# Sample attention values with the probabilities stationary in four column groups, and the sample's mLSTM state products gathered ahead of the normaliser's

## The chip, the cores and the metric

The kernel runs on one core of one Trainium2 chip. The metric is the device time in microseconds (us) of one call, as the median of several executions. A core has five engines that run their own instruction streams: TensorE (PE in the profile, with its weight loads listed apart as PEld), VectorE (DVE), ScalarE (ACT), GpSimd (POOL) and SyncE (SP), which here issues DMAs only. They meet at semaphores. SBUF is the on-chip memory, PSUM the small memory that TensorE writes and the others read back.

## The reference, cut to what matters

The program is one inference step of a two-layer decoder. In each layer an RMSNorm and one input projection feed three head groups (mLSTM, retention, sliding-window attention); their outputs are gated, concatenated and projected back to the residual stream. It is done for a prompt (1 x 2048 tokens) and for a sample (8 sequences x 8 new tokens, with states and a window cache of 128 rows). The change touches the sample alone. Of its attention, the values:

```python
    p = jnp.exp(s - m[..., None])
    denom = jnp.sum(p, axis=-1) + jnp.exp(sink - m)
    o = jnp.einsum('bnhgqk,bnkhd->bnqhgd', p / denom[..., None], vb)
    return o.reshape(B, T, A_DIM), k_all[:, -WINDOW:], v_all[:, -WINDOW:]
```

Here 8 query heads share 2 key heads (4 each), so one sequence has 4 heads x 8 tokens = 32 probability rows per key head, over 128 cached keys and 8 new ones. Of the sample's mLSTM, the state and the normaliser:

```python
        C_new = decay[..., None, None] * C + jnp.einsum('bhs,bhsd,bhse->bhde', w_s, kc, vc)
        n_new = decay[..., None] * n + jnp.einsum('bhs,bhsd->bhd', w_s, kc)
```

## The kernel before, in words

Each layer has a prompt part (16 chunks of 128 tokens, with the input projection at L594 and L1084) and an output part. The output part multiplies 17 tiles (16 of the prompt, one of the sample's 64 tokens) by `w_out`, two halves of 512 columns each; a half is 24 matmuls of 128 x 512 in float16 (L1352). VectorE adds each half to the residual (L2360), and TensorE may start half h only when half h-2 has been added, since two PSUM banks alternate.

The sample's whole attention, mLSTM and retention is laid between those halves. Every engine has one generator of steps for it (`on_pe`, `on_act`, `on_dve` in `sample_parts`); `yield v` means that what follows is issued after half v + 5 (`SAMPLE_SHIFT = 5`), with the ScalarE's generator advanced once per tile, so after every second half. The order is thus written by hand: the engines' queues are in program order, and an event such as `o_psum` is a count on one semaphore per engine. In layer 0 TensorE also turns the next layer's weight maxima between halves (L538, L546, one matmul each).

The steps that matter:

- After half 15 (`yield 10`), TensorE multiplies the mLSTM weights by the values (L2762), and then, head by head, makes two state products (L2767: 32 rows of the array x 64 columns, 256 moving columns, one per half of the sequences) and one normaliser product (L2769: 64 x 64, 8 moving columns).
- After half 22 (`yield 17`), it makes the retention products (L2800, L2805) and then the attention values: for each of the 8 sequences `cv` (128 cached keys x 128 columns) stands in the array and 64 columns of transposed probabilities `pT` move (L2815), and then `vnew` (8 new keys x 128 columns) with `pTn` (L2816). The result is the output turned, with head dimensions on the partitions.
- VectorE copies it out in two copies of 64 partitions (L3094, step `yield 18`), and after half 24 (`yield 19`) TensorE transposes the normaliser state (L2821) and the attention output back to tokens (L2825).
- After half 25 VectorE scales and gates (L3111 to L3122), and after half 27 TensorE transposes the mixed result (L2832).

All of these matmuls are in float32, and each stands as two records in the trace (two passes over the array); transposes stand as one.

Of the kernel before, what the change touches and what calls it, by code (L numbers as in the profile page):

```python
# [31 lines left out]
DEC_BATCH, DEC_SEQ, PAST_LEN = 8, 8, 2048  # L32
HD, P = 64, 128
M_HEADS = R_HEADS = 4
A_HEADS, A_KV = 8, 2
# [5 lines left out]
TS = DEC_BATCH * DEC_SEQ  # L41
# [135 lines left out]
def build(nc, A, O):  # L177

    ctx = ExitStack()
    with ctx:  # L180
# [118 lines left out]
        def const(name, rows=P):  # L299
            lo, hi = C128[name]  # L300
            return k128[0:rows, lo:hi]
# [5 lines left out]
        ident = const("ident")  # L307
# [5 lines left out]
        T = [T01[:, 0:512], T01[:, 512:1024]]  # L313
        J = [J01[:, 0:512], J01[:, 512:1024]]
        B = [W03[:, 512 * i:512 * i + 512] for i in range(4)]
# [21 lines left out]
        pT = ST[:, 1024:2048].bitcast(F16).rearrange("p (s h c) -> p s h c", s=2, h=A_HEADS)  # L337
# [7 lines left out]
        kw = vaug_kw_wo[:, 260:516]  # L345
# [62 lines left out]
        class Order:  # L408
# [3 lines left out]
            def __init__(self, name, events):  # L412
# [2 lines left out]
        orders = [  # L415
            Order("sample_pe", ["xT_psum", "keys_psum", "gate_psum", "aqk_psum", "mqk_psum", "scores_psum",
                                "tok_psum", "mS_psum", "rqk_psum", "m_out_psum", "rS_psum", "pT_psum", "r_out_psum", "o_psum",
                                "nback_psum", "oT_psum", "mixT_psum"]),
            Order("sample_act", ["x_rstd", "uT_hi", "gexp", "keys0", "rows_ln", "mqk", "gate_ln", "rows_exp", "gate_first",
                                 "em", "probs", "rqk", "h_rstd", "nback", "mix_scaled", "mixT_hi"]),  # L420
            Order("sample_dve", ["x_var", "u", "uT", "gate_cap", "keys1", "rows_abs", "qA", "kA", "nT", "rows_scan", "rows",
                                 "gate_inverse", "max", "masked", "kw", "wM", "nint", "pnorm", "state_m", "wR", "pT",
                                 "state_r", "o", "h_var", "mix_max", "mixT"]),
            Order("sample_pool", ["rope_done", "kt", "gates", "vx_m", "vx_r"])]
        order_of = {e: o for o in orders for e in o.events}

        def raised(event):

            o = order_of[event]
            assert o.events[o.k % len(o.events)] == event, (event, o.events[o.k % len(o.events)])  # L430
            o.k += 1
            return o.sem

        def seen(event, layer):

            o = order_of[event]
            return o.sem, layer * len(o.events) + o.events.index(event) + 1
# [2134 lines left out]
        def sample_parts(layer):  # L2572
# [3 lines left out]
            def of_w(width, rows=P):  # L2576
                arena[0] += width
                assert arena[0] <= KT * IN_COLS
                return W[0:rows, arena[0] - width:arena[0]]
# [15 lines left out]
            qkM = of_w(4 * TS).rearrange("p (k t) -> p k t", k=4)  # L2595
            qkR = of_w(4 * TS).rearrange("p (k t) -> p k t", k=4)
            pT = of_w(512).rearrange("p (t r) -> p t r", t=4)
            kw = of_w(256, TS)
            kt = of_w(256, TS)
            sc = of_w(4 * (WINDOW + DEC_SEQ)).rearrange("p (t c) -> p t c", t=4)  # L2600
# [75 lines left out]
            def on_pe(pe):  # L2676
# [85 lines left out]
                    nc.tensor.matmul(B[3][0:TS, h * 65:(h + 1) * 65], EM[:, slot(h), :], vaug[:, h, :], start=True, stop=True)  # L2762
                for h in range(M_HEADS):
                    o = 64 * (h % 2)
                    k = kw[:, h * HD:(h + 1) * HD]
                    for g in range(2):
                        nc.tensor.matmul(T[g][o:o + 64, out_halves[h // 2]], k[token_halves[g], :],  # L2767
                                         vx[token_halves[g], h].rearrange("p b e -> p (b e)"), start=True, stop=True)
                    last_mm = nc.tensor.matmul(B[3][o:o + 64, 260 + 8 * (h // 2):268 + 8 * (h // 2)], k,  # L2769
                                               const("own", TS), start=True, stop=True)  # L2770
                last_mm.then_inc(raised("m_out_psum"), 1)
                yield 11

# [35 lines left out]
                last_mm.then_inc(raised("r_out_psum"), 1)  # L2809
                pe.wait_ge(*seen("pT", layer))  # L2810
                pe.wait_ge(S["vnew"], 16 * L1)
                for b in range(DEC_BATCH):
                    g, ts = b % 4, slice(b // 4 * 2, b // 4 * 2 + 2)
                    o = B[2][:, b * TS:(b + 1) * TS]
                    nc.tensor.matmul(o, cv[:, b, :], pT[:, ts, 32 * g:32 * g + 32], start=True, stop=False)  # L2815
                    last_mm = nc.tensor.matmul(o, vnew[:, b, :], pTn[:, ts, 32 * g:32 * g + 32], start=False, stop=True)  # L2816
                last_mm.then_inc(raised("o_psum"), 1)
                yield 19

                for p in range(PAIRS):  # L2820
                    last_mm = nc.tensor.transpose(T[0][0:DEC_BATCH, p * P:(p + 1) * P], nst[:, p, :], ident)  # L2821
                last_mm.then_inc(raised("nback_psum"), 1)
                pe.wait_ge(*seen("o", layer))
                for h in range(4):
                    last_mm = nc.tensor.transpose(T[1][0:TS, h * P:(h + 1) * P], oT[:, h].rearrange("p b t -> p (b t)"), ident)  # L2825
# [9 lines left out]
            def on_act(act):  # L2835
# [52 lines left out]
                for p in range(PAIRS):  # L2888
                    act.dma_start(O["ret_S_s"][layer].rearrange("b h d e -> b (h d) e")[:, P * p:P * p + P, :]
                                  .rearrange("b q e -> q b e"), Sst[:, p]).then_inc(S["stored"], 16)  # L2890
                yield 19
                act.wait_ge(*seen("h_var", layer))
                act_h.begin(act, layer)
                act_h.step(af(hl, hvar, ACT.Ln))
# [47 lines left out]
            def on_dve(dve):  # L2942
# [146 lines left out]
                                                     by_pair(W03[:, 0:1024], p), ALU.mult, ALU.add)  # L3089
                last_op.then_inc(raised("state_r"), 1)  # L3090
                dve.wait_ge(*seen("o_psum", layer))
                for kv in range(A_KV):
                    o = B[2].rearrange("p (b k h t) -> p k h b t", b=DEC_BATCH, k=A_KV, h=4)
                    op = V.tensor_copy(oT[64 * kv:64 * kv + 64], o[64 * kv:64 * kv + 64, kv])  # L3094
                op.then_inc(raised("o"), 1)
                yield 19

                dve.wait_ge(*seen("gates", layer))
# [106 lines left out]
```

## Time and profile before

| | |
|---|---|
| median of 3 runs | 2019.87 us (2018.62 to 2022.43) |
| span of the profiled execution, first to last instruction | 2008.0 us |
| the profiled execution's own time | not recorded apart; the median is 11.9 us over the span |
| TensorE matmuls, busy | 1956.3 us, 97% |
| TensorE weight loads, busy | 1102.6 us, 55% |
| VectorE, busy | 1665.4 us, 83% |
| ScalarE, busy | 902.0 us, 45% |
| mean granted TensorE clock | 0.990 |

The span is the time from the first to the last instruction on the core; what lies around it belongs to the measured time as well. Busy shares are averages over the whole span; the output part of layer 0 lies at about 845 to 1013 us and that of layer 1 at about 1832 to 1998 us. A matmul's duration includes the time in the array's pipeline, so in a dense stretch the distance from one start to the next, not the duration, is what it costs.

### The profile page before, as it was taken

How to read it: one execution, taken by the hardware profiler on the slowest of the kernel's cores; microseconds unless marked ns; L12 is line 12 of the kernel's file. 1: busy time of each engine (PE TensorE's matmuls, PEld its weight loads, DVE VectorE, ACT ScalarE, POOL GpSimd, SP SyncE). 2: the span in 40 equal slices, each digit the busy share in tenths (PEclk: the TensorE clock that was granted, in tenths of full speed). 3: DMA queues.
4: the chain of work that ended last, by engine and by line, in shares of the span. 5: the costliest groups of instructions: out<-in, count | busy, mean ns of one | idle time of the engine just before them, and what ended most of it. 6: DMA issues, size and time to landing. Idle time of an engine off the chain costs nothing.

```text
span 2008.0 us, 37423 instructions
## 1 busy us (share of the span) xinstructions
PE 1956.3 (97%) x13370; PEld 1102.6 (55%) x13370; DVE 1665.4 (83%) x4130; ACT 902.0 (45%) x2370; POOL 305.9 (15%) x288
## 2 busy tenths in 40 slices
PE   6999999999999999999999999999999999999998
PEld 3555555555555555444455555555555555554453
DVE  7888888888888889664478888888888888888756
ACT  7844454444444446231266444444454445452100
POOL 3011111111111111120011111112111111111100
PEclk9999999999999999999999999999999999999989
DMA  9222222222222224995532222222222222558552
GB/s 336 56 41 62 51 50 50 51 66 53 50 50 50 55 58 134 204 264 142 184 135 61 63 60 50 50 50 50 62 55 55 54 50 50 125 131 191 144 134 94
DMA packets 303429, 184.14 MB, mean 92 GB/s; under 512 B 267847, under 2 KB 277000, under 8 KB 303180
## 3 DMA queue, kind: packets, MB, share of 16 engines
q1 hardware_dynamic: 287348, 151.36, 31.0%
q0 software_dynamic: 7424, 29.43, 4.2%
q10 hardware_dynamic: 8568, 2.18, 0.5%
q8 instruction: 54, 0.88, 0.2%
q14 instruction: 35, 0.29, 0.1%
HBM read 85.24 MB, written 41.06 MB: 63 GB/s over the span
## 4 chain that ended last, share of the span: by engine, by line
PE 84%; DVE 10%; ACT 2%; issue 2%; DMA 1%; DVEq 0%; ACTq 0%
PE J L594 52%; PE J L1352 14%; PE W L1024 2%; PE W L1120 2%; PE W L1150 1%; DMA ST<-ST 1%; PE W L1138 1%; PE W L1109 1%; PE J L1084 1%; ACT W L578 1%; PE T L1129 1%; DVE W L585 1%; PE W L1039 1%; PE W L1051 1%; PE W L1044 1%
## 5 line engine op out<-in xcount | busy, mean ns | idle before, releaser
L594 PE MATMUL J<-W,uT_mix 128*128 128x512 f16 (+2 forms) x3072 | 607.9, 355 | 5.6 <-DVE W L585 4.8
L594 PE MATMUL J<-W,x_mix 128*128 128x512 f16 (+2 forms) x3072 | 603.9, 353 | 3.6 <-issue 2.3
L594 PEld LDWEIGHTS J<-W,uT_mix 128*128 128x128 f16 x3072 | 296.0, 99 | 275.8 <-issue 10.3
L594 PEld LDWEIGHTS J<-W,x_mix 128*128 128x128 f16 x3072 | 295.3, 98 | 270.7 <-issue 6.4
L1471 ACT ACTIVATE PB<-J,out_scale 128x512 f32<-128x512 f32 (+2 forms) x224 | 133.2, 595 | 301.3 <-PE J L594 292.3
L1352 PE MATMUL J<-W,EM_qkR_mix 128*128 128x512 f16 x480 | 115.3, 379 | 0.0
L2468 POOL TENSOR_TENSOR ST<-HH,ge 128x512 f32<-128x512 f32 x32 | 41.4, 1294 | 426.5 <-DVE HH L1911 426.5
L2477 POOL TENSOR_TENSOR ST<-ST,ge 128x512 f32<-128x512 f32 x32 | 67.8, 2120 | 230.8 <-DVE ST L1958 230.8
L1352 PE MATMUL J<-W,x_mix 128*128 128x512 f16 x400 | 99.2, 387 | 0.0
L1435 ACT ACTIVATE sc_xr<-sc_xr,small 128x128 f32<-128x128 f32 x256 | 98.5, 386 | 0.0
L1352 PE MATMUL J<-W,uT_mix 128*128 128x512 f16 x400 | 96.9, 381 | 0.0
L1441 ACT ACTIVATE ST<-ST,small 128x1024 f16<-128x1024 f32 x32 | 36.8, 1149 | 127.8 <-DVE small L1974 127.8
L2472 POOL TENSOR_TENSOR ge<-ge,PB 128x512 f32<-128x512 f32 x32 | 40.8, 1274 | 256.9 <-DVE ge L1882 256.9
L1352 PEld LDWEIGHTS J<-W,EM_qkR_mix 128*128 128x128 f16 x480 | 47.0, 98 | 55.5
L1743 ACT ACTIVATE small_o<-small_o 128x1 f32<-128x1 f32 (+1 forms) x17 | 3.4, 203 | 144.6 <-DVE small_o L2381 144.6
L1352 PEld LDWEIGHTS J<-W,x_mix 128*128 128x128 f16 x400 | 40.0, 100 | 48.5 <-issue 4.6
L1880 DVE TENSOR_TENSOR ge<-ge,gr 128x512 f32<-128x512 f32 (+1 forms) x96 | 57.6, 600 | 10.5 <-ACT gr L1408 9.5
L1352 PEld LDWEIGHTS J<-W,uT_mix 128*128 128x128 f16 x400 | 39.4, 98 | 46.5 <-issue 1.1
L1478 ACT ACTIVATE PB<-J 128x512 f16<-128x512 f32 x32 | 19.0, 595 | 100.4 <-PE J L594 100.4
L1882 DVE SCALAR_TENSOR_TENSOR ge<-ge,gr 128x512 f32<-128x512 f32 (+1 forms) x96 | 59.8, 622 | 3.3
L2360 DVE SCALAR_TENSOR_TENSOR sc_xr<-J,tok_inv,sc_xr 128x512 f32<-128x512 f32 x20 | 14.9, 747 | 56.3 <-PE J L1352 56.3
L2488 POOL TENSOR_TENSOR ge<-ge,PB 128x256 f32<-128x256 f32 x32 | 23.9, 745 | 211.5 <-DVE ge L1882 211.5
(486 smaller groups left out, 3621.0 us busy)
## 6 DMA issues: line engine op xcount, KB each, us to landing
W<-in_w_in POOLq DMA_DIRECT2D x8, 2048.0 KB, 11.4
mix_d<-ST SPq DMA_DIRECT2D x32, 512.0 KB, 2.6
sc_xr<-in_x_prompt SPq DMA_DIRECT2D x20, 512.0 KB, 4.1
sc_xr<-x SPq DMA_DIRECT2D x20, 512.0 KB, 3.8
ST<-in_w_in POOLq DMA_DIRECT2D x4, 2048.0 KB, 12.7
W<-in_w_out SPq DMA_DIRECT2D x4, 2048.0 KB, 9.1
PB<-in_x_prompt SPq DMA_DIRECT2D x6, 512.0 KB, 4.1
x<-PB SPq DMA_DIRECT2D x6, 512.0 KB, 4.0
```

The source lines that it names most:

```text
L594: mm = nc.tensor.matmul(out, stationary(k, a), moving[:, k, b, :], start=(k == 0 and n == 0), stop=(k == KT - 1 and n == 2))
L1024: mm = MM(out[:, slots_of, :], qT16[64 * kv:64 * kv + 64, a, t, :], kT16[64 * kv:64 * kv + 64, slots_of, b, :], start=(i == 0), stop=(i == 2))
L1120: MM(B[3][:, h * 65:(h + 1) * 65], EM[:, slot(h), :], vaug[:, h, :], start=True, stop=True)
L1352: mm = nc.tensor.matmul(J[n], of_tile[:, s, k, :], w[:, cols], start=(k == 0 and i == 0), stop=(k == KT - 1 and i == 2))
L1435: op = af(sc[:, h, :], sc[:, h, :], ACT.Exp, bias=mx[:, h:h + 1], accum_out=rs[:, h:h + 1])
L1441: af(mix_rows[:, 0], mixrow, ACT.Copy, scale=mix_f).then_inc(E["mix_hi"], 1)
L1471: return af(dst, src, ACT.Copy, scale=scale)
L1880: V.tensor_tensor(y, y, y0, ALU.mult).then_inc(E["gate_inverses"], 1)
L1882: V.scalar_tensor_tensor(y, y, 2.0, y0, ALU.subtract, ALU.mult, reverse0=True).then_inc(E["gate_inverses"], 1)
L2468: G.tensor_tensor(mixmr, HH, ge[:, 256:768], ALU.mult).then_inc(E["mixmr_ready"], 1)
L2472: G.tensor_tensor(ge[:, 768:1280], ge[:, 768:1280], PB[:, AZ:IN_COLS], ALU.mult).then_inc(E["gates_a"], 1)
L2477: G.tensor_tensor(mixa, mixa, ge[:, 768:1280], ALU.mult).then_inc(E["mixa_ready"], 1)
```

## The change

In `on_pe` the eight sequences' value products become sixteen pairs: the probabilities of one sequence and one of its two key heads (128 keys x 32 rows) stand in the array, in the column group 32g of the sequence, and 64 columns of cached values move; the four sequences b = g or 4 + g of one t stand in the four column groups, first all four for the cache, then all four for the new keys. The output then has (head, token) rows on the partitions and head dimensions on the columns. VectorE copies it to SBUF in one copy, `o_rows` (in the memory of `kTS`), TensorE transposes it in two transposes of 128 x 128 (`o_turned_psum`), ScalarE copies these to `oT`, and the four transposes that follow move from after half 24 to after half 25. The normaliser's four products come after all eight state products of the mLSTM.

```diff
@@ orders
-                                "nback_psum", "oT_psum", "mixT_psum"]),
+                                "nback_psum", "o_turned_psum", "oT_psum", "mixT_psum"]),
...
-                                 "state_r", "o", "h_var", "mix_max", "mixT"]),
+                                 "state_r", "o_rows", "h_var", "mix_max", "mixT"]),
@@ sample_parts
+            o_rows = kTS.rearrange("p b c -> p (b c)")[:, 0:256]
@@ on_pe, yield 10
                 for h in range(M_HEADS):
                     o = 64 * (h % 2)
-                    k = kw[:, h * HD:(h + 1) * HD]
                     for g in range(2):
-                        nc.tensor.matmul(T[g][o:o + 64, out_halves[h // 2]], k[token_halves[g], :],
+                        nc.tensor.matmul(T[g][o:o + 64, out_halves[h // 2]], kw[token_halves[g], h * HD:(h + 1) * HD],
                                          vx[token_halves[g], h].rearrange("p b e -> p (b e)"), start=True, stop=True)
-                    last_mm = nc.tensor.matmul(B[3][o:o + 64, 260 + 8 * (h // 2):268 + 8 * (h // 2)], k,
-                                               const("own", TS), start=True, stop=True)
+                for h in range(M_HEADS):
+                    o = 64 * (h % 2)
+                    last_mm = nc.tensor.matmul(B[3][o:o + 64, 260 + 8 * (h // 2):268 + 8 * (h // 2)],
+                                               kw[:, h * HD:(h + 1) * HD], const("own", TS), start=True, stop=True)
@@ on_pe, yield 17
-                for b in range(DEC_BATCH):
-                    g, ts = b % 4, slice(b // 4 * 2, b // 4 * 2 + 2)
-                    o = B[2][:, b * TS:(b + 1) * TS]
-                    nc.tensor.matmul(o, cv[:, b, :], pT[:, ts, 32 * g:32 * g + 32], start=True, stop=False)
-                    last_mm = nc.tensor.matmul(o, vnew[:, b, :], pTn[:, ts, 32 * g:32 * g + 32], start=False, stop=True)
+                for t in range(4):
+                    for g in range(4):
+                        nc.tensor.matmul(B[2][32 * g:32 * g + 32, HD * t:HD * t + HD], pT[:, t, 32 * g:32 * g + 32],
+                                         cv[:, t // 2 * 4 + g, t % 2 * HD:t % 2 * HD + HD], start=True, stop=False)
+                    for g in range(4):
+                        last_mm = nc.tensor.matmul(B[2][32 * g:32 * g + 32, HD * t:HD * t + HD], pTn[:, t, 32 * g:32 * g + 32],
+                                                   vnew[:, t // 2 * 4 + g, t % 2 * HD:t % 2 * HD + HD], start=False, stop=True)
@@ on_pe, yield 19
                 last_mm.then_inc(raised("nback_psum"), 1)
+                pe.wait_ge(*seen("o_rows", layer))
+                for half_of in range(2):
+                    last_mm = nc.tensor.transpose(B[2][:, 256 + P * half_of:256 + P * half_of + P],
+                                                  o_rows[:, P * half_of:P * half_of + P], ident)
+                last_mm.then_inc(raised("o_turned_psum"), 1)
+                yield 20
+
                 pe.wait_ge(*seen("o", layer))
@@ on_act, yield 19
+                act.wait_ge(*seen("o_turned_psum", layer))
+                for i in range(2):
+                    last_op = nc.scalar.copy(oT[:, :, 4 * i:4 * i + 4, :], B[2][:, 256 + P * i:256 + P * i + P]
+                                             .rearrange("p (g h t) -> p h g t", g=4, h=4))
+                last_op.then_inc(raised("o"), 1)
                 act.wait_ge(*seen("h_var", layer))
@@ on_dve, yield 18
-                for kv in range(A_KV):
-                    o = B[2].rearrange("p (b k h t) -> p k h b t", b=DEC_BATCH, k=A_KV, h=4)
-                    op = V.tensor_copy(oT[64 * kv:64 * kv + 64], o[64 * kv:64 * kv + 64, kv])
-                op.then_inc(raised("o"), 1)
+                V.tensor_copy(o_rows, B[2][:, 0:256]).then_inc(raised("o_rows"), 1)
```

On TensorE, in the place after half 22 of layer 0 (`W<-W` with 32x64 is a value product whose stationary is `pT`, `W<-W,PB` one whose stationary is `pTn`), the kernel before has

```order
L2800 MATMUL W<-W,HH 64x64 x4
L2805 MATMUL W<-W 64x256 x8
L2815 MATMUL W<-W 128x64
L2816 MATMUL W<-PB,W 128x64
L2815 MATMUL W<-W 128x64
L2816 MATMUL W<-PB,W 128x64
L2815 MATMUL W<-W 128x64
```

and so on to eight of each, and the changed one has

```order
L2802 MATMUL W<-W,HH 64x64 x4
L2807 MATMUL W<-W 64x256 x8
L2816 MATMUL W<-W 32x64 x4
L2819 MATMUL W<-W,PB 32x64 x4
L2816 MATMUL W<-W 32x64 x4
L2819 MATMUL W<-W,PB 32x64 x4
L2816 MATMUL W<-W 32x64 x4
L2819 MATMUL W<-W,PB 32x64 x4
L2816 MATMUL W<-W 32x64 x4
L2819 MATMUL W<-W,PB 32x64 x4
```

The 16 matmuls have become 32, in eight groups of four that write the four column groups, and the kind changes eight times instead of sixteen.

On TensorE after half 15 (mLSTM state products, `T<-W`, and normaliser products, `W<-k,W`), before:

```order
L2762 MATMUL W<-W,HH 64x65 x4
L2767 MATMUL T<-W 64x256 x2
L2769 MATMUL W<-k,W 64x8
L2767 MATMUL T<-W 64x256 x2
L2769 MATMUL W<-k,W 64x8
L2767 MATMUL T<-W 64x256 x2
L2769 MATMUL W<-k,W 64x8
L2767 MATMUL T<-W 64x256 x2
L2769 MATMUL W<-k,W 64x8
```

and now:

```order
L2763 MATMUL W<-W,HH 64x65 x4
L2767 MATMUL T<-W 64x256 x8
L2771 MATMUL W<-k,W 64x8 x4
```

The same 16 matmuls stand in three runs instead of nine.

On TensorE after halves 24 and 25 of layer 0, before:

```order
L2821 MATMUL T<-k,W 8x128 x2
L2825 MATMUL T<-k,W 64x128 x4
L546 MATMUL W<-top_one,k 128x1
L1352 MATMUL J<-vaug_kw_wo,uT_mix 128x512
```

and now:

```order
L2825 MATMUL T<-k,W 8x128 x2
L2829 MATMUL W<-k,W 128x128 x2
L546 MATMUL W<-top_one,k 128x1
L1352 MATMUL J<-vaug_kw_wo,uT_mix 128x512
L1352 MATMUL J<-W,uT_mix 128x512
L1352 MATMUL J<-vaug_kw_wo,uT_mix 128x512
L1352 MATMUL J<-qkM_wo,uT_mix 128x512
L1352 MATMUL J<-W,uT_mix 128x512
L1352 MATMUL J<-qkM_wo,uT_mix 128x512
L1352 MATMUL J<-W,uT_mix 128x512 x18
L2836 MATMUL T<-k,W 64x128 x4
```

Two transposes (L2829) are new, and the four (L2836) stand one half, 24 matmuls, later.

## Rows read from the trace of the kernel before

**Rows 1.** The page: busy time by engine, and the chain by engine.

```profile
PE 1956.3 (97%) x13370; PEld 1102.6 (55%) x13370; DVE 1665.4 (83%) x4130; ACT 902.0 (45%) x2370; POOL 305.9 (15%) x288
PE 84%; DVE 10%; ACT 2%; issue 2%; DMA 1%; DVEq 0%; ACTq 0%
```

**Rows 2.** Waits (us, times, longest), 840:1060 for PE, then 940:1060 for DVE.

```profile
PE W L2762 <- DVE W L3041: 1.5, 1, 1.5
PE J L594 <- issue: 1.4, 1, 1.4
...
DVE sc_xr L2360 <- PE J L1352: 23.4, 4, 16.5
```

**Rows 3.** Timeline of PE, layer 0, after half 22 (start, us, what).

```profile
946.24 0.68 PE L2800 MATMUL W<-W,HH 64*64 64x64 f32 x8
946.85 1.09 PE L2805 MATMUL W<-W 32*64 32x256 f32 x16
947.87 0.43 PE L2815 MATMUL W<-W 128*128 128x64 f32 x2
948.24 0.43 PE L2816 MATMUL W<-PB,W 8*128 8x64 f32 x2
...
955.21 0.69 PE L2815 MATMUL W<-W 128*128 128x64 f32 x2
955.83 0.69 PE L2816 MATMUL W<-PB,W 8*128 8x64 f32 x2
956.44 0.37 PE L538 MATMUL W<-k,small 128*1 128x128 f32 x1
956.61 0.63 PE L1352 MATMUL J<-vaug_kw_wo,x_mix 128*128 128x512 f16 x1
957.03 0.63 PE L1352 MATMUL J<-W,x_mix 128*128 128x512 f16 x1
```

**Rows 4.** Timeline of PE, the same place in layer 1.

```profile
1934.58 0.43 PE L2815 MATMUL W<-W 128*128 128x64 f32 x2
...
1943.32 0.61 PE L1352 MATMUL J<-vaug_kw_wo,uT_mix 128*128 128x512 f16 x1
```

**Rows 5.** Stretches: length, PE, PEld, DVE, ACT, POOL busy, granted clock, DMA.

```profile
901.96:908.78 6.82, 6.82 (x26) 2.89 (x25) 0.80 (x2) 0.00 (x0) 0.00 (x0) 0.50 0.68 201
949.75:959.98 10.23, 10.23 (x32) 6.72 (x32) 0.00 (x0) 0.00 (x0) 0.00 (x0) 0.50 0.10 42
1888.00:1894.00 6.00, 5.60 (x42) 2.73 (x41) 5.09 (x17) 0.00 (x0) 0.00 (x0) 1.00 0.69 210
1936.20:1946.43 10.23, 10.23 (x32) 6.88 (x33) 1.40 (x2) 0.00 (x0) 0.00 (x0) 0.50 0.29 103
```

**Rows 6.** Timeline of PE after half 15: layer 0, then layer 1.

```profile
900.01 0.65 PE L2762 MATMUL W<-W,HH 64*64 64x65 f32 x8 [1.46 <-DVE W L3041]
900.59 0.65 PE L2767 MATMUL T<-W 32*64 32x256 f32 x4
904.97 0.37 PE L538 MATMUL W<-k,small 128*1 128x128 f32 x1
905.13 0.63 PE L1352 MATMUL J<-vaug_kw_wo,x_mix 128*128 128x512 f16 x1
...
1890.80 0.65 PE L2767 MATMUL T<-W 32*64 32x256 f32 x4
1891.38 0.28 PE L2769 MATMUL W<-k,W 64*64 64x8 f32 x2
1893.95 0.39 PE L1352 MATMUL J<-vaug_kw_wo,uT_mix 128*128 128x512 f16 x1
1894.18 0.38 PE L1352 MATMUL J<-W,uT_mix 128*128 128x512 f16 x1
```

**Rows 7.** Timeline of PE: products that stand in several tiles of the array.

```profile
862.72 0.69 PE L2707 MATMUL W<-W 64*32 64x136 f32 x32
1041.30 2.81 PE L1084 MATMUL J<-W,gr 128*64 128x256 f16 x48
```

**Rows 8.** Timeline of layer 1 after half 24, all engines, to the gating.

```profile
1953.96 0.85 DVE L3094 COPY W<-W 64x256 f32<-64x256 f32 x2
1955.21 0.38 PE L2821 MATMUL T<-k,W 128*8 128x128 f32 x2
1955.86 0.38 PE L1352 MATMUL J<-vaug_kw_wo,x_mix 128*128 128x512 f16 x1
1967.04 0.68 DVE L3114 TENSOR_TENSOR W<-T,ge 64x512 f32<-64x512 f32 x1
```

More of the change, by code:

```diff
@@ L417, in build @@
                                 "tok_psum", "mS_psum", "rqk_psum", "m_out_psum", "rS_psum", "pT_psum", "r_out_psum", "o_psum",
-                                "nback_psum", "oT_psum", "mixT_psum"]),
+                                "nback_psum", "o_turned_psum", "oT_psum", "mixT_psum"]),
             Order("sample_act", ["x_rstd", "uT_hi", "gexp", "keys0", "rows_ln", "mqk", "gate_ln", "rows_exp", "gate_first",
-                                 "em", "probs", "rqk", "h_rstd", "nback", "mix_scaled", "mixT_hi"]),
+                                 "em", "probs", "rqk", "o", "h_rstd", "nback", "mix_scaled", "mixT_hi"]),
             Order("sample_dve", ["x_var", "u", "uT", "gate_cap", "keys1", "rows_abs", "qA", "kA", "nT", "rows_scan", "rows",
                                  "gate_inverse", "max", "masked", "kw", "wM", "nint", "pnorm", "state_m", "wR", "pT",
-                                 "state_r", "o", "h_var", "mix_max", "mixT"]),
+                                 "state_r", "o_rows", "h_var", "mix_max", "mixT"]),
             Order("sample_pool", ["rope_done", "kt", "gates", "vx_m", "vx_r"])]
```

## The prediction

> **What bounds the kernel now.** I read the page's shares and chain first [rows 1]: TensorE is busy 97% of the span and carries 84% of the chain, with DVE at 10%. An average over stages is not yet a bound for the stage that the change touches, so next I read who waits for whom there [rows 2]. In 840:1060 TensorE waits 1.5 us once for VectorE (ahead of L2762) and has no other wait in the whole output part of layer 0; VectorE on the other side waits 23.4 us in four places for TensorE, 16.5 us of it in one piece while the attention values are made. So between the halves every microsecond of TensorE is one of the span, and whatever follows waits for it in the same way. The timeline then prices the pieces, and the stretches with the granted clock say what they cost beyond themselves.
>
> **The attention values, before.** In layer 0 they begin at 947.87 and the next work begins at 956.44: 8.57 us [rows 3]. In layer 1 they take from 1934.58 to 1943.32, 8.74 us [rows 4]. One matmul (two passes) takes 0.36 us at first (947.87 to 948.24, rounded up there), 16 of them 5.8 us, and 955.83 - 955.21 = 0.62 us at the end. The difference is the clock: in 949.75:959.98 and 1936.20:1946.43 the granted clock is 0.50 [rows 5], which is the 1.2 GHz level against 2.4 GHz; in layer 0 it fell 3.5 us after the small float32 products had begun at 946.24 [rows 3]. The low level outlives them. Dense matmuls start 0.42 us apart at 956.61 and 957.03 [rows 3] and 0.22 us apart at 1893.95 and 1894.18 [rows 6]. From 956.61 to 959.98 these are 8 matmuls x 0.21 = 1.7 us lost; from 1943.32 to 1946.43 they are 7 x 0.21 = 1.5 us. The value stage thus costs 8.57 + 8.74 = 17.3 us and a tail of 3.2 us.
>
> **The attention values, after.** Thirty-two matmuls, in eight groups of four. No row shows a group of four column groups with 128 rows. Three rows lie near:
> - That tiles of one kind run beside each other: L2707 has 32 passes of 136 columns, eight tiles at a time, from 862.72 on with 0.69 us busy, 0.022 us a pass [rows 7]. With all 128 rows in the array, as here, L1084 has two column groups and 48 matmuls of 256 columns in 2.81 us, 0.059 us each; a 512-column one takes 0.22 us alone, so half of that, 0.11, would be the price without overlap. Column groups with the full depth of rows overlap.
> - What a short group costs with its change of kind: one normaliser product, two passes of 8 columns, lies between two others and takes 0.21 us (two L2767 products begin at 1890.80, L2769 at 1891.38, and the four rounds of 0.58 + x end at 1893.95, so x = (3.15 - 4 x 0.58) / 4 = 0.21) [rows 6]. The two L2767 products, two passes of 256 columns side by side, take 0.58 us. That is (0.58 - 0.21) / (2 x 248) = 0.00075 us per column and pass.
> - So two passes of 64 columns with the change of kind: 0.21 + 2 x 56 x 0.00075 = 0.29 us. Eight groups: 2.35 us per layer. This is the value I take.
>
> The bounds: without any price for the change of kind, 16 passes x 0.022 us as L2707 x 4 = 1.4 us. At the other end the four tiles go one after another: 64 passes at the 0.0725 us of L2762 (0.58 us from 900.01 to 900.59 for 8 [rows 6]), 4.6 us, and with a change of kind each 5.4 us at full clock.
>
> A rule speaks against the 0.29, and I weigh it here. In L2762 all eight passes use the same 64 rows and the same 64 columns of the array and yet begin 0.0725 us apart, with loads of 0.13 us among them, so loads lie beside products of the same rows. The Trainium skill ("TensorE: Matmul & The Clock Gate", section "Measured speedup vs the span model") says that a weight load overlaps with products in flight only where the row groups differ; by that rule L2762 would be slower than it is, and the trace does not agree. For L2815 it could hold: there 0.36 us pass for two passes of 64 columns. So I keep its consequence as a rival, priced from L2815.
>
> With 2.35 us the stage saves 8.57 - 2.35 = 6.2 us in layer 0 and 8.74 - 2.35 = 6.4 us in layer 1, 12.6 us. The clock: the small products (L2800, L2805 and the values) last 1.6 + 2.35 = 4.0 us instead of 10.2. Before, it fell in both layers here, while in 1888.00:1894.00, with 3.7 us of small products up to 1893.95, it stayed at 1.00 [rows 5, 6]. No row decides for a stretch between these, so I count one fall in the two layers, at 1.5 us as in layer 1's tail. The tails save 3.2 - 1.5 = 1.7 us.
>
> **The mLSTM products.** In layer 1 the four rounds take from 1890.80 to 1893.95, 3.15 us at full clock. In layer 0 the clock fell on the way (0.50 in 901.96:908.78 [rows 5]) and they take from 900.59 to 904.97, 4.38 us. Now the eight state products stand together, as the eight of L2805 do, which take 947.87 - 946.85 = 1.02 us [rows 3]; two heads with different columns and two halves with different rows run at once. The four normaliser products: the first 0.21 us, the other three two passes each at 0.0725 or less, up to 0.2 us; I take 0.4. Together 1.4 us: saved 1.75 us in layer 1 and 3.0 us in layer 0. Bounds for the normalisers: 0.8 us if each costs the 0.21 of now, 0.2 if three vanish beside the first. In layer 0 dense matmuls ran at the low level from 905.13 to 908.78, 1.8 us lost. The wait of 1.46 us and the small products ahead of the fall (at 901.96) are unchanged, so I let the clock still fall there and give back 0.2 us only; if it stays up it is 1.8. Sum: 4.95 us.
>
> **The new turn.** After half 24 of layer 1 two transposes of the state and four of the output cost 1955.86 - 1955.21 = 0.65 us of TensorE, about 0.11 each [rows 8]. Now there are eight, 0.88 us, in two places, for which I add the 0.21 us of the short L2769: 1.1 us, so 0.45 us more per layer, 0.9 us in all. Bounds: 0.2 us per layer if the second break in the dense run is free, 0.95 if the two wide ones cost the 0.36 us of L2815.
> The waits: TensorE waits for `o_rows` after half 24, with the whole of half 25 queued behind. VectorE's two copies end at 1953.96 + 0.85 = 1954.81 and TensorE arrives at 1955.2, a margin of 0.4 us [rows 8]. One copy of the same 256 columns takes half of that, so the margin grows to 0.8 us. VectorE's step ahead does not move, and its idle time while the values are made (16.5 us in layer 0 [rows 2]) only shrinks by 6 us. ScalarE's two copies have a half, 5 us, until TensorE asks for `o`; behind them ScalarE has nothing that is wanted before the head norms. The output's transposes end some 5 us later than before, about 1961.5 against VectorE's L3114 at 1967.04: 5 us to spare. So the whole turn costs TensorE's 0.9 us and nothing else. If ScalarE were late, each microsecond would stand on TensorE.
>
> **The sum.** -12.6 (values) - 1.7 (tails) - 4.95 (mLSTM) + 0.9 (turn) = -18.35 us. The durations are those of the profiled execution, with a span of 2008.0 us: 1989.6 is the span expected. The median of the runs is 11.9 us over that span, which the change does not touch: 2019.87 - 18.35 = 2001.5 us.
>
> **The rivals.**
> - *Loads not hidden.* Each group costs what one matmul of L2815 costs, 0.36 us: 8 x 0.36 = 2.9 us, and the small products last 4.5 us, so that the clock falls in both layers: 2 x 0.55 + 1.5 = +2.6, 2004.1 us. For it speaks the 0.36 of L2815, against it L2762. Chance 15%. (The Trainium skill's rule on loads above leads here, if it holds.)
> - *Column groups one after another.* 5.4 us at full clock, stretched as before by the fall (8.57 / 5.8 = 1.48) to 8.0: 0.65 us per layer saved and the tails unchanged: -1.3 - 4.95 + 0.9 = -5.35, 2014.5 us. L1084 speaks against it. 5%.
> - *The gain is taken back at the layer's turn.* The next layer's weights (loads, ScalarE and VectorE scaling) would be late and leave a hole in TensorE. Against it: the loads are released by TensorE's own steps after half 27 and move with them, and the only hole there now is 1.4 us [rows 2]. If half of layer 0's gain of 10 us were lost: +5, 2006.5. 5%.
> - *Slower.* Each of the 32 matmuls costs the 0.36 us of a matmul whose kind differs from its neighbour's, as L2815 and L2816 do now: 11.6 us at full clock, and x 1.48 = 17.1 us. Then 2 x (17.1 - 8.65) = +16.9, less 4.95, plus 0.9: +12.9, 2032.8 us. It decides from 0.22 us a matmul on ((17.3 + 4.95 - 0.9) / 64 / 1.48). Place: TensorE after half 22. The rows of L2707 and L1084, where tiles of one kind begin together, speak against it. 3%.
> - *The clock never falls.* Both value stages and layer 0's mLSTM step stay at the high level: -1.5 - 1.6, 1998.4 us. 22%.
>
> My forecast has the remaining 50%.
>
> **How the numbers follow.** The forecast's own range is 1999 to 2004.5. With the clock staying up it reaches down to 1998, with cheaper groups (1.4 us a layer) to 1997. The first rival lies within, the third is at 2006.5. I give 1996.5 to 2008, which leaves out the second and the fourth rival and some of the noise of the median (2018.62 to 2022.43 among three runs). Faster by over 0.2% (4 us, about what a measurement of this kernel can tell from no change) is all but the slower rival and a rest of mishaps: 95%; within 0.2%: 2%; slower: 3%.
>
> **What would show it.** The value products of a layer within 2.0 to 2.9 us from L2816's first start to L538 or L1352; the records of a group of four within 0.05 us of each other; the granted clock at 1.00 around them, or 0.50 for a few us behind; L2767 x 16 records in about 1.0 us; no wait of TensorE for `o_rows` or `o`. Wrong would be: starts within a group spaced by 0.07 us or more, a wait of TensorE after half 24 or 25, or a new hole at the turn of the layers at about 1000 us.

## The result

| | median | runs |
|---|---|---|
| before | 2020.04 us | 2018.62 to 2022.43 (4) |
| after | 1988.46 us | 1987.86 to 1992.03 (4) |

The ratio is 0.9874, 95% interval [0.9854, 0.9895]. The medians alone are 31.6 us apart (0.9844), which lies outside that interval; the last experiments come back to this and leave it open. On three chips measured later (3, 12 and 5) the kernel before had medians of 2010.93, 2012.82 and 2010.70 us, and the changed one, on two of them, 1989.53 and 1988.38 us, with ratios of 0.989 [0.9875, 0.9905] and 0.9893 [0.9877, 0.991]. The change takes some 22 us off there. The forecast was 2001.5 us with a range of 1996.5 to 2008, so the time lies below the range, while the forecast difference was 18.35 us.

**The profile after.** Its execution took 1992.03 us, with a span of 1990.2 us: 1.8 us lie around the span. It is also the slowest of the four; the others have spans of 1986.1 to 1987.2. Of the page, the lines that answer to [rows 1]:

```profile
PE 1939.8 (97%) x13438; PEld 1089.9 (55%) x13438; DVE 1664.5 (84%) x4128; ACT 902.8 (45%) x2374; POOL 305.9 (15%) x288
PE 85%; DVE 9%; ACT 3%; issue 2%; DMA 1%; DVEq 0%; ACTq 0%
```

TensorE is 16.5 us less busy with 68 more records, and it is still what bounds the kernel. Of the waits of TensorE in 840:1060, the two longest answer to [rows 2] (us, times, longest):

```profile
PE W L2763 <- DVE W L3057: 1.5, 1, 1.5
PE J L594 <- issue: 1.4, 1, 1.4
```

There is none for `o_rows` or `o`. VectorE's longest wait for TensorE has shrunk from 16.5 to 9.8 us. The timeline of TensorE after half 22 of layer 0 (start, us, what) answers to [rows 3]:

```profile
944.82 0.67 PE L2802 MATMUL W<-W,HH 64*64 64x64 f32 x8
945.42 1.09 PE L2807 MATMUL W<-W 32*64 32x256 f32 x16
946.45 0.32 PE L2816 MATMUL W<-W 128*32 128x64 f32 x8
946.69 0.32 PE L2819 MATMUL W<-W,PB 8*32 8x64 f32 x8
...
948.42 0.27 PE L538 MATMUL W<-k,small 128*1 128x128 f32 x1
948.53 0.52 PE L1352 MATMUL J<-vaug_kw_wo,x_mix 128*128 128x512 f16 x1
948.84 0.63 PE L1352 MATMUL J<-W,x_mix 128*128 128x512 f16 x1
...
955.39 0.38 PE L1352 MATMUL J<-vaug_kw_wo,uT_mix 128*128 128x512 f16 x1
```

Eight groups take from 946.45 to 948.42, 1.97 us, 0.247 us each. In layer 1 they take as long, from 1924.83 to 1926.80. The products of the mLSTM, in layer 0 and then in layer 1, answer to [rows 6]:

```profile
902.37 1.09 PE L2767 MATMUL T<-W 32*64 32x256 f32 x16
903.39 0.40 PE L2771 MATMUL W<-k,W 64*64 64x8 f32 x8
903.73 0.27 PE L538 MATMUL W<-k,small 128*1 128x128 f32 x1
903.83 0.38 PE L1352 MATMUL J<-vaug_kw_wo,x_mix 128*128 128x512 f16 x1
...
1882.84 1.09 PE L2767 MATMUL T<-W 32*64 32x256 f32 x16
1883.86 0.40 PE L2771 MATMUL W<-k,W 64*64 64x8 f32 x8
1884.20 0.39 PE L1352 MATMUL J<-vaug_kw_wo,uT_mix 128*128 128x512 f16 x1
```

1.02 us for the state products and 0.34 for the normaliser's. The granted clock in two stretches (length, PE, PEld, DVE, ACT, POOL busy, clock, DMA) answers to [rows 5]:

```profile
904.30:907.65 3.35, 3.35 (x9) 1.14 (x8) 0.28 (x1) 0.00 (x0) 0.00 (x0) 0.50 0.87 259
948.65:952.00 3.35, 3.35 (x10) 1.21 (x8) 0.00 (x0) 0.00 (x0) 0.00 (x0) 0.50 0.30 109
```

The clock still fell to its low level (1.2 GHz) behind both small stretches of layer 0, but for 3.4 us each instead of 6.8 and 10.2, and behind those of layer 1 not at all.

**Where the 17.8 us between the two spans are.** They can be read by how far a stage's ends have moved against the trace before. For the value stage of each layer its end is the start of half 24, which before stood here (PE timelines of layers 0 and 1):

```profile
963.46 0.38 PE L1352 MATMUL J<-vaug_kw_wo,uT_mix 128*128 128x512 f16 x1
...
1950.03 0.38 PE L1352 MATMUL J<-vaug_kw_wo,x_mix 128*128 128x512 f16 x1
```

| stage | before | after | moved | gained |
|---|---|---|---|---|
| mLSTM, layer 0: L2762 / L2763 starts | 900.01 | 901.79 | +1.78 | |
| dense matmuls behind it | 905.13 | 903.83 | -1.30 | 3.08 |
| values, layer 0: L2800 / L2802 starts | 946.24 | 944.82 | -1.42 | |
| half 24 starts | 963.46 | 955.39 | -8.07 | 6.65 |
| half 26 starts (the turn lies between) | 974.89 | 967.04 | -7.85 | -0.22 |
| mLSTM, layer 1 | 1890.23 to 1893.95 | 1882.26 to 1884.20 | -7.97 to -9.75 | 1.78 |
| values, layer 1 | 1932.95 to 1950.03 | 1923.20 to 1931.99 | -9.75 to -18.04 | 8.29 |
| the turn, layer 1 | 1961.04 | 1943.23 | -17.8 | -0.23 |

The parts of the change add up to 19.4 us. Nearly all of the rest, 1.8 us the other way, is there before the change's first instruction runs: in this execution the clock was at its low level in 805.30:808.65, which it was not before.

### The profile page after: what moved, and what is told of

Same layout as the page of the kernel before. It is cut to its first block, busy times and chain, and to the rows that moved or that the text cites. A ratio compares the mean times of both kernels' runs of the same rounds, so it can differ in the third digit from the quotient of the medians.

```text
span 1990.2 us, 37561 instructions
## 1 busy us (share of the span) xinstructions
PE 1939.8 (97%) x13438; PEld 1089.9 (55%) x13438; DVE 1664.5 (84%) x4128; ACT 902.8 (45%) x2374; POOL 305.9 (15%) x288
## 4 chain that ended last, share of the span: by engine, by line
PE 85%; DVE 9%; ACT 3%; issue 2%; DMA 1%; DVEq 0%; ACTq 0%
PE J L594 53%; PE J L1352 14%; PE W L1024 2%; PE W L1120 2%; PE W L1150 1%; PE W L1138 1%; PE W L1109 1%; DMA ST<-ST 1%; PE J L1084 1%; ACT W L578 1%; PE T L1129 1%; DVE W L585 1%; PE W L1051 1%; PE W L1039 1%; PE W L1044 1%
## 5 line engine op out<-in xcount | busy, mean ns | idle before, releaser
L1402 ACT ACTIVATE gr<-ge 128x512 f32<-128x512 f32 (+1 forms) x96 | 52.9, 551 | 5.4 <-DVE ge L1872 5.4
```

Source lines behind the costliest of these rows:

```text
L1402: af(gr[:, lo:hi], ge[:, lo:hi], ACT.Ln).then_inc(E["gate_firsts"], 1)
```

## Experiments

**1. The kernel before again, the changed one again, and each part alone.** These four ran on one chip. The first is the unchanged file; the third keeps the old mLSTM products (nine runs) in the changed kernel, and the fourth has the gathered ones in the kernel before:

```diff
 # third: in the changed kernel, back to the old order
                 for h in range(M_HEADS):
                     o = 64 * (h % 2)
+                    k = kw[:, h * HD:(h + 1) * HD]
                     ...
-                for h in range(M_HEADS):
-                    o = 64 * (h % 2)
-                    last_mm = nc.tensor.matmul(B[3][o:o + 64, 260 + 8 * (h // 2):268 + 8 * (h // 2)],
-                                               kw[:, h * HD:(h + 1) * HD], const("own", TS), start=True, stop=True)
+                    last_mm = nc.tensor.matmul(B[3][o:o + 64, 260 + 8 * (h // 2):268 + 8 * (h // 2)], k,
+                                               const("own", TS), start=True, stop=True)
```

> The kernel before, unchanged, profiled with its own time beside its span. Theory A (the clock): the difference of 11.9 us between the profiled span (2008.0) and the median (2019.87) is no constant that lies around the span, since for the changed kernel only 1.8 us lie there; most executions of the kernel before have spans of 2015 to 2020 us because TensorE's clock is at its low level in more or longer stretches. Then this run has a span about 1.8 us under its own time, and where the span is some 10 us over 2008.0 its granted clock is at 0.50 in more stretches. Rival B: 10 us lie around the span in this kernel; then the span is 2008 again at a time of 2018 to 2020. Against the kernel before: ratio 1.000.

Measured: 2009.64 us (2007.06 to 2015.65, 12 runs) against 2010.93 for the kernel before (17 runs), ratio 1.000 [0.9987, 1.0013]. The profiled execution took 2009.34 us with a span of 2007.5 us. In all these executions 1.8 or 1.9 us lie around the span. Rival B is out: the 11.9 us of the prediction were no constant. Theory A's spans of 2015 to 2020 us did not come either: those of all 29 executions lie between 2004.0 and 2014.4. By the same 1.8 us the first profile, with its span of 2008.0, was that of an execution of about 2009.8 us (an estimate), near the median here.

> The changed kernel again, to size the effect. From the two profiles the spans differ by 17.8 us (2008.0 to 1990.2); the medians differ by 31.6. Theory A: the time is between these, 20 to 32 us under the kernel before (ratio 0.984 to 0.990), as the kernel before loses more to the low clock than its profiled execution did. Rival B: 17.8 us plus a constant, ratio 0.991.

Measured: 1989.53 us (1988.76 to 1989.97), ratio 0.989 [0.9875, 0.9905]: 21.4 us by the medians. That lies in theory A's band, and 0.991 is outside the interval.

> The attention values and their new turn alone; the mLSTM state and normaliser products stand as before. From the profiles: the value stage 8.57 to 1.98 us in layer 0 and the like in layer 1, with the tails and the turn some 15 us; ratio 0.9925. If the clock's low level takes more in the usual execution of the kernel before, up to 20 us (0.990).

Measured: 1997.04 us (1993.4 to 1999.09), ratio 0.9925 [0.991, 0.994]: 13.9 us by the medians, and the ratio that was expected.

> The mLSTM products gathered alone; the attention values as before. From the profiles 3 to 5 us (layer 0 3.1 us, layer 1 1.8 us), ratio 0.9975. Theory A allows up to 10 us more where the clock fell in layer 1's mLSTM step in usual executions of the kernel before.

Measured: 2002.01 us (1999.99 to 2005.46), ratio 0.9955 [0.9939, 0.9971]: 8.9 us, and by the interval between 5.8 and 12.3. The medians of the parts add up: 13.9 + 8.9 = 22.8 against 21.4. Gathered alone, the mLSTM products gain 9 us and not 5. The starts of the stages in three profiles from the same chip show where (PE timelines; one execution each):

| start of | before (first run) | mLSTM alone (fourth) | both (second) | gained, alone | gained, both |
|---|---|---|---|---|---|
| mLSTM step, layer 0 | 899.74 | 901.06 | 900.71 | | |
| retention products | 945.94 | 942.40 | 943.62 | 4.86 | 3.29 |
| half 24, behind the values | 963.13 | 958.29 | 952.51 | 1.30 | 8.30 |
| half 26, behind the turn | 974.56 | 969.72 | 964.16 | 0.00 | -0.22 |
| mLSTM step, layer 1 | 1889.72 | 1884.75 | 1879.19 | 0.13 | 0.13 |
| dense matmuls behind it | 1893.45 | 1886.68 | 1881.13 | 1.80 | 1.79 |
| retention products | 1932.45 | 1925.68 | 1920.13 | 0.00 | 0.00 |
| half 24, behind the values | 1949.52 | 1941.43 | 1928.92 | 1.32 | 8.28 |
| half 26, behind the turn | 1960.54 | 1952.44 | 1940.16 | 0.01 | -0.22 |

The stretches at the value stage of layer 0, before and with the mLSTM alone, and the one behind the mLSTM step of the latter:

```profile
949.40:959.60 10.20, 10.20 (x32) 6.79 (x32) 0.00 (x0) 0.00 (x0) 0.00 (x0) 0.50 0.09 35
948.55:955.30 6.75, 6.75 (x20) 3.47 (x21) 0.00 (x0) 0.00 (x0) 0.00 (x0) 0.50 0.00 0
903.10:942.30 39.20, 39.20 (x203) 17.93 (x201) 22.96 (x50) 7.52 (x20) 3.25 (x5) 1.00 0.73 192
```

Alone, 2.6 of the 9.4 us stand in the two value stages, whose instructions are those of the kernel before: the low level lasted 6.8 us there instead of 10.2. Why it was shorter stays open. Another 1.6 stand in layer 0, where the clock did not fall behind the gathered products, as it did for 3.4 us with both parts. With both parts the mLSTM's own places gain 3.29 + 1.79 = 5.1 us, and the sum of that column is 21.4 us, as much as the medians differ. So the part is worth some 5 us within the whole change, and what it gains alone includes what the clock gave back elsewhere.

The profile of the third kernel, which still has the old mLSTM products, shows the clock at work in the step itself. In layer 1 (PE timeline, then the stretch):

```profile
1884.00 0.65 PE L2768 MATMUL T<-W 32*64 32x256 f32 x4
...
1886.65 1.11 PE L2768 MATMUL T<-W 32*64 32x256 f32 x4
1887.69 0.38 PE L2770 MATMUL W<-k,W 64*64 64x8 f32 x2
1888.01 0.61 PE L1352 MATMUL J<-vaug_kw_wo,uT_mix 128*128 128x512 f16 x1
1888.41 0.63 PE L1352 MATMUL J<-W,uT_mix 128*128 128x512 f16 x1
```

```profile
1885.95:1892.70 6.75, 6.75 (x24) 2.54 (x21) 0.76 (x2) 0.00 (x0) 2.32 (x4) 0.50 0.70 92
```

The same instructions that ran at full clock in the first profile [rows 6] here lost it in the middle and kept it low for 6.8 us: the step took 4.01 us instead of 3.15, and the dense matmuls behind it start 0.42 us apart. In all three profiles of the kernel before, the step took 3.15 us in layer 1 at full clock, so a loss there is shown for the third kernel only.

**2. What a group costs.** The value products of the changed kernel in three other orders, read from the trace alone.

```diff
 # the cached values alone, groups of four column groups
-                    for g in range(4):
-                        last_mm = nc.tensor.matmul(B[2][32 * g:32 * g + 32, HD * t:HD * t + HD], pTn[:, t, 32 * g:32 * g + 32],
-                                                   vnew[:, t // 2 * 4 + g, t % 2 * HD:t % 2 * HD + HD], start=False, stop=True)
 # one column group after the other, the new keys left out here too
-                for t in range(4):
-                    for g in range(4):
+                for g in range(4):
+                    for t in range(4):
```

> The changed kernel with the products of the new keys left out, so that the four groups of cached values (four column groups each, 128 rows) follow one another with no change of kind between them. In the changed kernel a group costs 0.247 us. Theory K (change of kind): about half of that is the change; the four groups take 0.45 to 0.6 us from the first start to the next work. Rival L (loads and issue): the price belongs to the group whatever stands beside it; then 4 x 0.247 = 1.0 us.

> The same sixteen products of cached values, new keys left out, but in the other order: four that use the same column group follow one another, so neighbours cannot run beside each other. Theory C (column groups overlap): 32 passes one after another at the 0.058 to 0.0725 us of L2762, 1.9 to 2.3 us, three to four times the run before. Rival N (nothing overlapped, the change paid by its shorter loads): the same time as the run before.

Timelines of PE, first the groups and then the one-column order:

```profile
944.58 0.65 PE L2816 MATMUL W<-W 128*32 128x64 f32 x32
945.17 0.27 PE L538 MATMUL W<-k,small 128*1 128x128 f32 x1
```

```profile
947.12 1.39 PE L2816 MATMUL W<-W 128*32 128x64 f32 x32
948.44 0.27 PE L538 MATMUL W<-k,small 128*1 128x128 f32 x1
```

The groups take 0.58 us, at the upper end of theory K's band: rival L (1.0 us) falls. Four groups without a change between them and one at the end are 0.58, and four groups with a change behind each are 4 x 0.247 = 0.99, so a change costs (0.99 - 0.58) / 3 = 0.14 us and the two passes of a group 0.11, if the groups of new keys cost what those of cached ones do. The Trainium skill ("TensorEngine Tiling (Array Packing)", section "Key Properties") says that a switch of the tiling mode drains the engine; the runs here put 0.14 us on it.

In the one-column order the same instructions take 1.32 us, 2.3 times as long. Theory C is right in its direction and wrong in its size, and rival N is out: the last matmuls of one column group still ran beside the first of the next. Within a column group passes began 0.056 us apart, all 128 rows and the same 32 columns in use, so loads were hidden there too. The Trainium skill's rule that loads overlap only where row groups differ, weighed in the prediction ("TensorE: Matmul & The Clock Gate", where it stands in section "The mechanism"), does not hold for this order, nor for L2762. It is not refuted for the old products. Records of single instructions, L2815 of the kernel before at full clock and the same products in the third order, below (durations in ns, least, median, greatest):

```profile
L2815 PEld LDWEIGHTS W<-W x6: 186/188/189, 947.9 to 949.4; 128*128 128x128 f32 x6
L2815 PE MATMUL W<-W x6: 275/299/323, 947.9 to 949.5; 128*128 128x64 f32 x6
L2816 PEld LDWEIGHTS W<-W x18: 106/108/109, 1932.0 to 1935.7; 128*32 128x32 f32 x18
L2816 PE MATMUL W<-W x18: 219/231/243, 1932.0 to 1935.7; 128*32 128x64 f32 x18
```

With 128 stationary columns a load took 0.19 us and the two passes of one matmul began 0.16 us apart (its row in [rows 3] lasts 0.43 us, of which the second pass is 0.27); with 32 columns these are 0.11 and 0.08 (0.30 less 0.22). So part of the old price of 0.36 us seems to belong to the wide stationary operand and not to the change of kind; it is not shown, since no run changes the width alone. An estimate: the old stage is 16 x 0.36 = 5.8 us at full clock and the new one 1.97; eight changes fewer, at 0.14 each, are 1.1 of the 3.8 us between them, if a change cost as much in the old shapes, and the other 2.7 would belong to narrower loads and to groups that run side by side.

```diff
 # each cached product followed by its new-key product
                     for g in range(4):
                         nc.tensor.matmul(...pT..., start=True, stop=False)
-                    for g in range(4):
                         last_mm = nc.tensor.matmul(...pTn..., start=False, stop=True)
```

> The changed kernel with each product of cached keys followed at once by its product of new keys, so that the kind changes 32 times instead of 8 and no two neighbours of one kind stand together. If a change of kind costs 0.10 to 0.15 us and a matmul's two passes 0.11: 32 x 0.21 to 0.26 = 6.7 to 8.3 us at full clock, more where the clock falls (it then does in both layers). With the price of the slower rival of the prediction, 0.36 us a matmul: 11.6 us and more.

Measured: 2008.79 us, one run. In layer 1 the 32 matmuls take from 1932.01 to 1941.03, 9.0 us, in layer 0 10.3 (PE timeline, with a row of either clock):

```profile
1932.01 0.30 PE L2816 MATMUL W<-W 128*32 128x64 f32 x2
1932.24 0.29 PE L2818 MATMUL W<-W,PB 8*32 8x64 f32 x2
1932.46 0.30 PE L2816 MATMUL W<-W 128*32 128x64 f32 x2
...
1940.33 0.42 PE L2816 MATMUL W<-W 128*32 128x64 f32 x2
1940.68 0.42 PE L2818 MATMUL W<-W,PB 8*32 8x64 f32 x2
1941.03 0.61 PE L1352 MATMUL J<-vaug_kw_wo,uT_mix 128*128 128x512 f16 x1
```

0.225 us each at full clock, which is 7.2 for 32, within the expected band, and 0.35 at the low level. A single matmul with its change costs nearly what a group of four does (0.247). The step from a cached product to its new-key product, which adds to the same PSUM columns, takes 0.23 us, and the step to the next cached product, which writes others, 0.22: so the price does not come from adding to the same place. Between 1.97 and 9.0 us the order alone decides: stationary probabilities with alternating kinds are as slow as the old products, and the low clock is back in both layers.

**3. The values half a tile later.**

```diff
                 last_mm.then_inc(raised("r_out_psum"), 1)
+                yield 18
+
                 pe.wait_ge(*seen("pT", layer))
```

> The changed kernel with the value products one half later: after half 23, apart from the retention products after half 22, so that TensorE's small float32 products stand in two stretches of 1.6 and 2.0 us with a dense half between, instead of one of 3.6 us. Theory T (the small stretch still costs clock in part of the executions): the clock no longer falls there, 0 to 3 us off, on average 1 us, ratio to the kernel before 0.9885 where the changed kernel has 0.989. Rival: one more break in the dense run and a later output cost 0.3 us, and nothing comes back.

Measured: 1990.04 us (1988.63 to 1994.65, 6 runs), ratio 0.9886 [0.9867, 0.9904], on a chip where the kernel before had 2012.82. In its profile no stretch in 943.00:960.00 was at the low level:

```profile
943.00:960.00 17.00, 17.00 (x154) 8.39 (x152) 5.86 (x11) 0.43 (x2) 0.00 (x0) 1.00 0.57 149
```

But the ratio cannot be told from the changed kernel's 0.989. In one of two more profiles of that kernel the clock did not fall there either, and there the stretch from L2816's first start to half 24 is 1.7 us shorter (7.26 against 8.94). So it costs this only at times, and a microsecond on average lies well within the interval. Undecided.

**4. Two kinds only, and the two kernels on a third chip.** Since a change of kind costs 0.14 us, all cached products go first and all new-key products after them. Only the first matmul of each column group has `start`, and only the last has `stop`:

```diff
                 for t in range(4):
                     for g in range(4):
                         nc.tensor.matmul(B[2][32 * g:32 * g + 32, HD * t:HD * t + HD], pT[:, t, 32 * g:32 * g + 32],
-                                         cv[:, t // 2 * 4 + g, t % 2 * HD:t % 2 * HD + HD], start=True, stop=False)
+                                         cv[:, t // 2 * 4 + g, t % 2 * HD:t % 2 * HD + HD], start=(t == 0), stop=False)
+                for t in range(4):
                     for g in range(4):
                         last_mm = nc.tensor.matmul(B[2][32 * g:32 * g + 32, HD * t:HD * t + HD], pTn[:, t, 32 * g:32 * g + 32],
-                                                   vnew[:, t // 2 * 4 + g, t % 2 * HD:t % 2 * HD + HD], start=False, stop=True)
+                                                   vnew[:, t // 2 * 4 + g, t % 2 * HD:t % 2 * HD + HD], start=False, stop=(t == 3))
```

> A version that should beat the changed kernel: all sixteen products of cached values first, then all sixteen of the new keys, with start only on the first of each column group, so that the kind changes twice instead of eight times. From the run with the cached values alone (four groups in 0.58 us) the stage should take 2 x 0.58 = 1.2 us instead of 1.98, 0.8 us less per layer, 1.6 us in all; ratio about 0.988 where the changed kernel has 0.989. Rival: the drop is lost in the spread of the clock and the ratio is that of the changed kernel.

Measured: 1985.41 us (1984.3 to 1988.14, 4 runs), ratio 0.9881 [0.9865, 0.9898]; the changed kernel on the same chip 1988.38. The stage (PE timeline, layer 0):

```profile
941.65 0.65 PE L2816 MATMUL W<-W 128*32 128x64 f32 x32
942.24 0.65 PE L2820 MATMUL W<-W,PB 8*32 8x64 f32 x32
942.82 0.27 PE L538 MATMUL W<-k,small 128*1 128x128 f32 x1
```

1.17 us instead of 1.97: 0.8 us a layer, as expected. The medians differ by 3.0 us, more than the 1.6, with a mean clock of 0.994 to 0.997; the intervals of the two ratios overlap, so the gain is shown by the trace and not by the times. Its median is the lowest of all versions.

> The kernel before once more, with every execution's span and granted clock. Open is where the first median of 2020 us came from, since 40 executions after it lay between 2005.9 and 2017.4. Theory A: the spread of one program is the clock's; spans of executions with a mean clock of 0.987 or less are 5 us or more longer than with 0.990 or more, and the time is 1.8 us over the span in all. Rival H: chips differ; then the whole set on this one lies at 2018 to 2022 at the same clock.

Measured: 2009.33 us (2006.74 to 2015.52, 11 runs), ratio 0.9992 [0.998, 1.0005]. Over the 66 executions of the kernel before on three chips, the 27 with a mean clock of 0.990 or more have spans with a median of 2006.5 us (2004.0 to 2008.1), and the 12 with 0.987 or less one of 2012.8 (2009.9 to 2016.1). The mean clocks of the two groups differ by 0.0036, which is 7 us of a span of 2010, near the 6.3 found. Theory A stands for the spread. Rival H as stated (a chip at 2018 to 2022) was not met: all 66 lie between 2005.88 and 2017.88, so no execution reached the 2018.62 to 2022.43 of the first four.

> The changed kernel on the same chip as the two runs above: 1988 to 1990 us, a spread of about 1 to 4 us against some 10 us of the kernel before; ratio 0.989 to 0.990 by theory A. By rival H it would be at 1988 while the kernel before is at 2020 on the same chip, 0.9845.

Measured: 1988.38 us (1986.96 to 1989.7), ratio 0.9893 [0.9877, 0.991]. All executions of the changed kernel lie between 1986.96 and 1992.03 us at mean clocks of 0.993 to 0.996, on every chip that it met.

## Why the prediction was wrong, point by point

**The step that failed: "The median of the runs is 11.9 us over that span, which the change does not touch".** 1.8 or 1.9 us lie around the span in every execution whose span was listed. If so in the first four too, whose spans are not on record, the other 10 were a difference between the profiled execution and those of the median, and they did not stay: with 1.8 the same sum gives 2008.0 - 18.35 + 1.8 = 1991.5 us, against 1988.46. No row showed anything around the span. The table of times before gave the profiled execution's own time as not recorded apart, and I filled the gap with an assumption and gave it no range. What the four first executions of the kernel before spent their 10 us on stays open: the clock explains a spread of 2006 to 2018, and 2020 was never seen again.

**The 3 us that are left** are the difference between 18.35 forecast and 21.4 found in the table of experiment 1: 2.3 from the values (16.6 against 14.3), 0.5 from the turn, 0.3 from the mLSTM's places and the turn of the layers (each rounded up).

**Values, 12.6 us forecast for the stage and 1.7 for the tails.** Right in mechanism, a little low in size. The group costs 0.247 us where 0.29 was taken, the stage 1.97 where 2.35. In the first pair of profiles values with tails gained 6.65 + 8.29 = 14.9 against 14.3. Column groups run beside each other, and the change of kind has a price. That the clock fell in one of the two layers, as counted, was partly luck: it fell behind the values of layer 0 in two profiles of the changed kernel and of neither layer in the third, which is what the rival "the clock never falls" says of this stage, and there they gained 16.6. The rival of exposed loads (0.36 a group) fell. The slower rival is a true mechanism that this order of instructions avoids, and its price was too high: with 32 changes of kind (experiment 2, alternating kinds) the stage takes 9 to 10 us, 0.225 us a matmul at full clock, and that kernel's 2008.79 us is level with the one before, as the rival's own turning point of 0.22 us says.

**mLSTM, 4.95 us forecast.** Right in size within the whole change: 3.08 + 1.78 = 4.86 between the first two profiles and 5.1 between the two of experiment 1. Alone it gained 8.9 us (0.9955) over many executions, and the profiles of experiment 1 put the rest on a low level that lasted less long elsewhere too, of which the forecast says nothing.

**The turn, 0.9 us forecast.** 0.22 + 0.23 = 0.45 us, near the lower bound of 0.2 a layer. The two wide transposes follow the two narrow ones without a change's price (in layer 1 they start at 1937.39 and 1937.17, and the dense matmuls at 1937.61). No wait came: VectorE's single copy takes 0.42 us for the 0.85 of [rows 8].

**The turn of the layers** gave nothing back: the table's shifts are the same at half 26 of layer 0 (-7.85) and at the mLSTM step of layer 1 (-7.97).

**The range** was too narrow on the low side for two reasons: the assumed constant had no bounds, and "the clock never falls" was priced from two places in one profile. The mean clock of the kernel before lies between 0.986 and 0.992 from one execution to the next, so the low level lasts longer in some of them than in the profiled ones, which all had 0.990; where, no profile shows.

## What to carry to other kernels

The price of small float32 products here was set more by their order than by their number: each change of kind (the shape that they occupy in the array) cost 0.14 us, and four neighbours in different column groups cost about half of what one matmul costs between two changes. Put those of one shape together, with neighbours in different column groups. Whether a narrow stationary operand alone helps was not tested. A profile's span and the median of the runs belong together only if the profiled execution's own time is known; otherwise forecast the difference between spans, and widen the range by the spread of the executions. Where a program has stretches of small products on TensorE, price them over several executions, since the clock falls in some and not in others, and a change in one stretch can alter how long it stays low in another.

## What the runs showed of the hardware

- A group of four float32 matmuls in four column groups, 128 rows and 64 columns moving, costs 0.11 us, and a change of kind 0.14 us at full clock; one such matmul between two changes costs 0.225.
- Two float32 passes of 64 moving columns began 0.16 us apart with 128 stationary columns, 0.08 with 32, and 0.056 in a run of passes on the same 128 rows and 32 columns.
- TensorE lost its clock while the trace shows it busy: in 1885.95:1892.70 of the third kernel it is busy for 6.75 of 6.75 us at 0.50. The Trainium skill ("TensorE: Matmul & The Clock Gate", section "Part 1: The HAM clock gate (the "warmup" mystery)") ties the gate to how busy the array was; here the busy time that the profile counts does not tell when the level falls.
- The spread of one program on one core goes with its mean clock: 12 us (0.6%) for the kernel before over three chips, and 5 us for the changed one.
